# A 96-byte pad on the right-hand side of the on-chip memory, and one tiny buffer declared later

### What is the reference?

```python
# first block, for layer in range(2):
x = x + jnp.concatenate([y_tok, y_mem], axis=-1) @ w_out[layer]
hm = rmsnorm(x, mlp_norm[layer])                                        # (256, 1024)
x = x + jnp.square(jax.nn.relu(hm @ w_up[layer])) @ w_down[layer]       # 1024 -> 4096 -> 1024
...
# second block:
y_b = ssd_mix(p_ssd, ...)                                               # (256, 2048)
merged = g_a * (y_a @ w_up_rwkv[l]) + g_b * (y_b @ w_up_ssd[l])         # 2048 -> 1024
```

### What does the change do?

A buffer of 96 bytes per partition that nothing uses is declared first of all on the right, so every later buffer on that side begins 96 bytes lower. In the MLP the 8-byte buffer `begun` is declared after `hid` and `rec` instead of before them, so that these two begin where the split weights end. No instruction is added or removed.

```diff
         x = sb("x", [P, NT, D])
         hT = sb("hT", [P, KD, S])
+        sb("right_edge", [P, 24], side="right")
...
                 w_split = [(first, sb("mlp_w_" + part, [P, 2, KD * UC // 2], F32R, on=on))
                            for part, first in zip(("hi", "lo"), w_first)]
-                begun = sb("mlp_begun", [1, 2], on=on)
                 hid = [sb("mlp_hid_" + part, [P, nm, S], F32R, on=on) for part in ("hi", "lo")]
                 rec = sb("mlp_rec", [P, nm, S], on=on)
+                begun = sb("mlp_begun", [1, 2], on=on)
```

### What does the profiler show before the change?

One profiled execution on the slowest core, in us unless ns is written; L12 is line 12 of the kernel. 1 busy time (PEld: TensorE's weight loads), 2 busy tenths in 40 slices (PEclk: granted clock), 3 DMA queues, 4 the chain that ended last, 5 costly groups with the idle time before them and its releaser, 6 DMA issues. The chain is left out here.

```text
span 1837.7 us, 31324 instructions
## 1 busy us (share of the span) xinstructions
PE 1691.4 (92%) x13407; PEld 1204.0 (66%) x13431; DVE 921.0 (50%) x1471; ACT 601.6 (33%) x875; POOL 34.3 (2%) x53
## 2 busy tenths in 40 slices
PE   7988999898789999998889999979979999999995
PEld 4976888665568887988887895557744444444442
DVE  2576555424865555787765775645642222121112
ACT  1534444213744444332003664534331111111110
POOL 2000000000000000010000000000000000000000
PEclk9999999998999999998999999989999999999998
DMA  8244454242074453420002541443579999999993
GB/s 316 93 183 183 183 183 160 92 147 92 7 269 183 183 183 114 168 88 14 4 4 93 184 145 63 160 166 110 205 301 429 427 426 428 427 427 427 427 427 150
DMA packets 101897, 379.91 MB, mean 207 GB/s; under 512 B 9980, under 2 KB 20463, under 8 KB 89227
## 3 DMA queue, kind: packets, MB, share of 16 engines
q1 hardware_dynamic: 101216, 377.89, 53.0%
q0 software_dynamic: 352, 0.15, 0.0%
q10 hardware_dynamic: 203, 0.04, 0.0%
HBM read 376.92 MB, written 1.14 MB: 206 GB/s over the span
## 5 line engine op out<-in xcount | busy, mean ns | idle before, releaser
L1315 PE MATMUL ps<-mlp_h,mlp_w_hi 128*128 128x512 f32 x512 | 179.1, 398 | 0.0
L3167 PE MATMUL ps<-weight_slots,moe_h 128*64 128x512 f32 x528 | 155.2, 594 | 6.8 <-DMA weight_slots<-in_w_exp_up 3.1
L1381 DVE TENSOR_TENSOR mlp_w_lo<-weight_slots,mlp_w_hi 128x2048 fp32r<-128x2048 f32 x60 | 134.9, 2290 | 45.6 <-ACT mlp_w_hi L1349 45.6
L3167 PE MATMUL ps<-moe_slots,moe_h 128*64 128x512 f32 x496 | 148.1, 593 | 4.0 <-DMA moe_slots<-in_w_exp_up 3.9
L3247 DVE TENSOR_TENSOR moe_hidT<-moe_silu,ps 128x256 f32<-128x256 f32 x32 | 13.5, 421 | 237.3 <-ACT moe_silu L3204 237.3
L1313 PE MATMUL ps<-mlp_h,mlp_w_lo 128*128 128x256 f32 x448 | 126.7, 283 | 0.0
L1349 ACT ACTIVATE mlp_w_hi<-weight_slots 128x2048 fp32r<-128x2048 f32 x60 | 111.4, 1904 | 43.0 <-PE ps L138 43.0
L3167 PEld LDWEIGHTS ps<-weight_slots,moe_h 128*64 128x64 f32 x528 | 50.4, 137 | 106.1 <-issue 105.3
L1315 PEld LDWEIGHTS ps<-mlp_h,mlp_w_hi 128*128 128x128 f32 x512 | 94.1, 190 | 17.5 <-issue 0.3
L136 PE MATMUL ps<-mlp_w_hi,mlp_hid_hi 128*128 128x512 f32 x256 | 101.3, 396 | 0.0
L138 PE MATMUL ps<-mlp_w_hi,mlp_hid_lo 128*128 128x512 f32 x256 | 101.2, 395 | 0.0
(11 more groups left out here) (641 smaller groups left out, 3944.9 us busy)
## 6 DMA issues: line engine op xcount, KB each, us to landing
weight_slots<-in_w_exp_gate SPq DMA_DIRECT2D x22, 2048.0 KB, 23.2
moe_slots<-in_w_exp_up SPq DMA_DIRECT2D x21, 2048.0 KB, 28.3
moe_slots<-in_w_exp_down SPq DMA_DIRECT2D x21, 2048.0 KB, 26.7
weight_slots<-in_w_in SPq DMA_DIRECT2D x20, 2048.0 KB, 7.9
weight_slots<-in_w_up SPq DMA_DIRECT2D x16, 2048.0 KB, 7.7
weight_slots<-in_w_down SPq DMA_DIRECT2D x16, 2048.0 KB, 7.6
weight_slots<-in_w_exp_up SPq DMA_DIRECT2D x11, 2048.0 KB, 27.2
weight_slots<-in_w_exp_down SPq DMA_DIRECT2D x11, 2048.0 KB, 25.7
```

Of the source, the lines that this page charges most:

```text
L1315: mm = pe.matmul(ps[:, m], hi, h_both[:, k, :], start=(k == 0), stop=(k == KD - 1), skip_group_check=True)
L1381: dve.tensor_tensor(piece_slot(w_split[1], jj), raw_piece(jj), piece_slot(w_split[0], jj).bitcast(F32), ALU.subtract).then_inc(w_lo, 1)
L3167: mm = pe.matmul(ps[side(kind), 0, :], h_sel[:, k, :], w[kind][:, k, :], start=(k == 0), stop=(k == KD - 1))
```

### How fast was the old version?

| | us |
|---|---|
| time before, median of 3 (1837.08 to 1841.11) | 1839.04 |
| span of the profiled execution | 1837.7 |
| TensorE matmul busy | 1691.4 (92%) |
| TensorE weight load busy | 1204.0 (66%) |
| VectorE busy | 921.0 (50%) |
| ScalarE busy | 601.6 (33%) |

### What was predicted before the run?

TensorE was taken to bound the kernel where the change acts; 5.4 us down, 1.5 us SSD up and 1.5 us wide up sum to 8.4 us, of which 8 were expected to arrive: 1831.0 us, range 1827 to 1837.

### Did it help?

New time over old: 0.995, so faster.

| | before | after |
|---|---|---|
| time, median of 5 runs each, us | 1838.85 (1837.08 to 1841.11) | 1831.03 (1828.84 to 1831.80) |
| ratio to before (the two medians alone give 0.9957) | | 0.995, 95% interval 0.9938 to 0.9962 |
| span of the profiled execution, us | 1837.7 | 1829.2 |
| TensorE matmul busy, us | 1691.4 | 1681.8 |
| mean granted clock of that execution | 0.974 | 0.976 |

What follows compares the result with a forecast made beforehand.

Steps and rivals of the forecast that it cites:

- The cause of the gain: Down and SSD up projections: 7 to 8 ns per matmul is the price of where the stationary operand begins.
- TensorE bounds the MLP, its matmuls back to back: Second layer's MLP: matmuls start without idle time, 233 ns each, so shortening one shortens the kernel if the splits keep up.
- Down projections, 768 matmuls at 7 ns, 5.4 us: MLP down projections: 768 matmuls each save 7 ns, 5.4 us; 1833.6 us if only these gain.
- The SSD's up projection, 192 at 8 ns, 1.5 us: SSD's up projection: 192 matmuls, at 397 ns against the gate projection's 389, each save 8 ns, 1.5 us.
- The MLP's wide up matmuls, 3 ns each, 1.5 us: MLP up projection: 512 wide matmuls, at 392 ns against 389, each save 3 ns, 1.5 us.
- 8 us in all: Whole kernel: the terms sum to 8.4 us, of which 8 were expected to arrive, giving 1831.0 us.
- Slower, at a chance of 0.05: Whole kernel: it gets slower, chance 0.05, beside faster 0.80 and within 0.2% 0.15.

Runs made afterwards that it cites:

- the last experiment: Against the kernel after: no right-hand pad, both SSD up operands 96 bytes past a multiple of 128, hidden pair 128 bytes further; 1834.29 us beside 1837.79 before.

### Why the prediction came out, and which of its steps did not

The prediction was 1831.0 us with a range of 1827 to 1837; measured were 1831.03 us, 7.8 us or 0.4% under the kernel before. Its parts fared unequally.

**The cause of the gain.** The prediction put the 7 ns between slow and fast matmuls down to where the stationary operand (the one loaded as weights) begins, by comparing the slow stages with the gate projection, whose matmuls took 389 ns and whose buffers the change leaves alone. That step failed. What counts is how the stationary and the moving operand lie to each other. With both operands of the MLP's down projection 32 bytes past a multiple of 64 its matmuls took 389 ns, the fast value; with the stationary one at a multiple of 64 and the moving one 32 past it, 396 ns, the slow one; with both at multiples of 64, but 64 bytes apart, 396 ns again. The SSD's up projection said the same: 389 ns with both operands 96 bytes past a multiple of 128, 398 ns with both at multiples of 64 and 64 apart. The main cause of the measured outcome is that the change puts the hidden pair and the SSD's transposed pair at the same place, modulo 512 bytes, as the weights that stream past them, which begin at multiples of 128 already. Multiples of 64 as such bring nothing: with a pad of 32 bytes instead of 96, and 64 unused bytes ahead of the hidden pair, the kernel took 1837.31 us beside 1837.79 before, one run each. The comparison that the prediction used could not tell the two readings apart, since the fast stage had both properties: operands at multiples of 64, and at the same place. The change gives its operands both as well, so the forecast held although its reason was wrong; that is luck. With the first property alone the matmuls stayed slow, at the 396 and 398 ns above.

**TensorE bounds the MLP, its matmuls back to back.** Right. Both MLPs kept TensorE busy for their whole length, 179.97 and 180.29 us before, 177.80 and 178.03 us after, and most of what the matmuls lost in spacing came off the stages, 4.4 us of 5.1. So ScalarE's and VectorE's splits kept up.

**Down projections, 768 matmuls at 7 ns, 5.4 us.** Right, if a little high: starts 233.3 ns apart became 226.7 ns apart, 6.6 ns times 768 or 5.1 us. With the 8-byte buffer moved alone and no pad, the down matmuls took 389 ns, and at an equal mean clock of 0.976 the kernel was 5.8 us faster than before (medians of four and of eight runs).

**The SSD's up projection, 192 at 8 ns, 1.5 us.** Right: its stage went from 45.2 to 43.5 us, its clock from 0.99 to 1.00 with it. With the pad alone its matmuls took 389 ns and those of the down projection still 396; the kernel then took 1836.62 us against 1840.21, more than this stage can give, its runs ranging from a mean clock of 0.974 to 0.980.

**The MLP's wide up matmuls, 3 ns each, 1.5 us.** Failed. The prediction took their 392 ns for the same loss. Their stationary operand moved to the same place as the moving one, from 96 bytes apart, and they gained nothing: the median went from 392 to 395 ns. The timeline shows the pattern. In the up projection a wide matmul, of 512 moving columns, and a narrow one, of 256, take turns. One row of each group of 16 matmuls (one `m` in the loop over hidden columns), before:

```profile
651.93 0.28 PE L1318 MATMUL ps<-mlp_h,mlp_w_lo 128*128 128x256 f32 x1
...
654.72 0.28 PE L1318 MATMUL ps<-mlp_h,mlp_w_lo 128*128 128x256 f32 x1
...
657.51 0.28 PE L1318 MATMUL ps<-mlp_h,mlp_w_lo 128*128 128x256 f32 x1
...
660.30 0.28 PE L1318 MATMUL ps<-mlp_h,mlp_w_lo 128*128 128x256 f32 x1
```

and after:

```profile
649.87 0.28 PE L1319 MATMUL ps<-mlp_h,mlp_w_lo 128*128 128x256 f32 x1
...
652.69 0.28 PE L1319 MATMUL ps<-mlp_h,mlp_w_lo 128*128 128x256 f32 x1
...
655.46 0.28 PE L1319 MATMUL ps<-mlp_h,mlp_w_lo 128*128 128x256 f32 x1
...
658.28 0.28 PE L1319 MATMUL ps<-mlp_h,mlp_w_lo 128*128 128x256 f32 x1
```

Before, each group took 2.79 us. After, they alternate, 2.82, 2.77, 2.82: every second one is faster, the others slower, and the sum of two is 5.59 against 5.58. Neighbouring groups read stationary columns 512 bytes apart. So same place is not the whole rule where wide and narrow matmuls take turns; why the first and third groups pay was not tried.

**8 us in all.** The operands' share is smaller: in the two traces the MLPs gave 2.2 and 2.3 us (4.4 before rounding, less than the 5.1 of their down matmuls) and the SSD's up projection 1.7, 6.1 together. The remainder to the measured 7.8 comes from stages whose matmuls did not change, above all the RWKV and SSD stage, 3.8 us shorter at a mean clock of 0.97 instead of 0.96, partly set off by an opening 2.6 us longer at 0.98 instead of 0.99. In 28 runs of the kernel before, a mean clock of 0.974 went with a median of 1841.3 us and 0.976 with 1837.95, so 3.4 us went with two thousandths of it. The fewer microseconds of the RWKV and SSD stage came without fast MLPs too: in the kernel with only the pad it took 476.2 us at a mean clock of 0.97, as after the change, and with the MLP's operands all 32 bytes past a multiple of 64, down matmuls fast, 479.5 us at 0.96, as before. Whether the change raises the clock or the runs fell so was not settled: with only the pad, and the down matmuls still slow, ten runs had mean clocks of 0.974 to 0.980; with the MLP's operands all 32 bytes past a multiple of 64, and the down matmuls fast, ten had 0.970 to 0.976. That the sum came out at 8 is thus partly luck: one term too many, 1.5 us, was balanced by stages that were not in it.

**Slower, at a chance of 0.05,** did not occur: the kernel is 7.8 us faster. Both MLPs ran at a mean clock of 0.99 before and after, and of the buffers on the right the SSD's pair went with a gain (397 to 389 ns), the first up weights with none (392 to 395 ns).

What the runs show is the size of the effect: the same stream of loads and matmuls has its starts 226.7 ns apart where the two operands lie alike and 233.3 where they lie 32 bytes apart, 6.6 ns or 2.9% more. What makes the difference was not shown; no run here took the loads away.

### What carries over to other kernels?

Where wide fp32r matmuls run back to back with a new stationary operand each, compare the starts of both operands modulo 512 bytes, and try them at the same place; here an allocation of 8 bytes ahead of the hidden pair went with 2.9% more from start to start of the down matmuls (233.3 against 226.7 ns). The alignment of each operand by itself told nothing here: with both at multiples of 64 bytes the medians were 389 ns at the same place and 396 and 398 ns at 64 apart. And when the expected gain is a few microseconds in a long kernel, read it from the spacing of the matmuls in the trace: in the 28 runs of the kernel before, two thousandths of the mean clock went with 3.4 us of the total.

### What did the runs show of the hardware?

- 128x512 fp32r matmuls with a weight load each started 226.7 ns apart in the down projection when both operands began at the same place modulo 512 bytes (after the change), 233.3 at 32 bytes apart (before), 232.3 at 128 apart (the last experiment). At 64 and 96 bytes apart their median durations were 396 to 398 ns, against 396 at 32. 256 bytes apart was not tried, so that 512 rather than 256 is the distance after which places are alike again was not shown. Tiles 512 bytes and multiples of it further on within the buffers made no difference in the down projection (after the change 389 to 393 ns over all 256 hi-by-hi matmuls).
- The start modulo 64 of both operands together made no difference: 389 ns at 0 bytes past a multiple of 128 (both stages after the change), at 32 (the down projection with both operands shifted) and at 96 (the SSD's up projection of the last experiment).
- The weight loads of the down projection kept their duration, 188 ns at the median in every kernel here; what changed is the matmul beside them, 389 to 396 ns.
